# GpSimd's weight splits issued as four operations of a quarter slab each

## What was changed

Each of a split's operations over the slab's whole width becomes four over a quarter of it, in the same order: all quarters of the gain product, then all of w_hi, then all of w_lo. The last quarter of each group carries the semaphore increment that the whole operation carried, and the waits are the same. For slabs of 1536 columns a quarter is 384 columns, otherwise 512. Nothing waits between the quarters of a group.

```diff
                 pool.wait_ge(w_staged, n * 32 + 32)
                 if gain is not None:
                     w3 = WST[:].rearrange("p (k n) -> p k n", k=C)
-                    g.tensor_tensor(w3, w3, vec(gain).unsqueeze(2).to_broadcast([P, C, 256]), ALU.mult).then_inc(w_scaled, 1)
+                    for u in range(4):
+                        last = g.tensor_tensor(w3[:, 2 * u:2 * u + 2, :], w3[:, 2 * u:2 * u + 2, :],
+                                               vec(gain)[:, 2 * u:2 * u + 2].unsqueeze(2).to_broadcast([P, 2, 256]), ALU.mult)
+                    last.then_inc(w_scaled, 1)
                     pool.wait_ge(w_scaled, n - S_Q + 1)
                 pool.wait_ge(w_used, n + 1)
-                g.tensor_tensor(WH[s][:, 0:cols], WST[:, 0:cols], ones[:, 0:1].to_broadcast([P, cols]), ALU.mult).then_inc(w_hi, 1)
+                quarter = cols // 4
+                parts = [slice(u * quarter, (u + 1) * quarter) for u in range(4)]
+                for part in parts:
+                    last = g.tensor_tensor(WH[s][:, part], WST[:, part], ones[:, 0:1].to_broadcast([P, quarter]), ALU.mult)
+                last.then_inc(w_hi, 1)
                 pool.wait_ge(w_hi, n + 1)
-                g.tensor_tensor(WL[s][:, 0:cols], WST[:, 0:cols], WH[s][:, 0:cols], ALU.subtract).then_inc(w_split, 1)
+                for part in parts:
+                    last = g.tensor_tensor(WL[s][:, part], WST[:, part], WH[s][:, part], ALU.subtract)
+                last.then_inc(w_split, 1)
```

## The computation

```python
def swiglu_ffn(x, w_gate_up, w_down):
    g, u = jnp.split(x @ w_gate_up, 2, axis=-1)
    return (jax.nn.silu(g) * u) @ w_down

for l in range(DEPTH):                       # DEPTH = 2, D_MODEL = 1024, D_FF = 2816
    xn = rmsnorm(x, norm_mix[l])
    if l < N_A_LAYERS:
        h, s_new = hgrn_mixer(xn, w_in_a[l], lbs[l], gnorm_a[l], w_out_a[l], s0)
    else:
        q = xn @ w_q_b[j]
        ...
        h = o.reshape(...) @ w_out_b[j]
    x = x + h
    x = x + swiglu_ffn(rmsnorm(x, norm_ffn[l]), w_gate_up[l], w_down[l])
    if l == N_A_LAYERS - 1:
        k_sh, v_sh = shared_kv(x, kv_norm, w_kv)
```

## The kernel as it stood

| what | before |
|---|---|
| time, median of 3 (lowest, highest) | 3066.99 us (3066.74, 3067.17) |
| profiled execution, its own time | 3068.63 us |
| span of the profiled execution | 3066.8 us |
| TensorE matmul, busy | 2871.7 us (94%) |
| VectorE, busy | 1322.3 us (43%) |
| GpSimd, busy | 956.9 us (31%), 270 instructions |
| w_hi, 128x2048 (L610) | 101 times, 3680 ns mean |
| w_lo, 128x2048 (L612) | 101 times, 4692 ns mean |
| gain product, 128x2048 (L607) | 12 times, 3730 ns mean |
| GpSimd idle ahead of w_hi, until TensorE frees a buffer (L698) | 1607.1 us |
| chain that ended last | TensorE 85%, VectorE 8%, issue 3%, ScalarE 2%, GpSimd 1% |

### One profiled run, no edit

The page is one execution under the profiler, slowest core; times in us unless marked ns, Lnnn a source line. Parts: engine busy times, 40 slices in busy tenths (PEclk is TensorE's granted clock), DMA queues, the critical chain, the costliest instruction groups (busy, mean ns, idle before and its releaser), DMA issues.

```text
span 3066.8 us, 43328 instructions
## 1 busy us (share of the span) xinstructions
PE 2871.7 (94%) x17949; PEld 2783.2 (91%) x17949; DVE 1322.3 (43%) x2077; ACT 585.0 (19%) x1157; POOL 956.9 (31%) x270
## 2 busy tenths in 40 slices
PE   4999999989899999999989989878969999999998
PEld 3999999989899999999979778757969999999998
DVE  6345555544533333333451554555153333333335
ACT  3122222221300000000120233334031000000003
POOL 3322332213243333433435320221143333433431
PEclk7999999989999999999999999988789999999999
DMA  3111111131111111111121111124311111111111
GB/s 97 35 43 50 50 50 50 47 104 39 42 42 56 42 47 51 42 55 42 56 91 49 51 38 38 46 70 157 119 43 56 42 52 45 42 56 42 42 55 56
DMA packets 201069, 170.82 MB, mean 56 GB/s; under 512 B 6154, under 2 KB 184957, under 8 KB 200894
## 3 DMA queue, kind: packets, MB, share of 16 engines
q1 hardware_dynamic: 160576, 134.30, 14.2%
q10 hardware_dynamic: 40318, 33.92, 3.4%
HBM read 142.86 MB, written 25.33 MB: 55 GB/s over the span
## 4 chain that ended last, share of the span: by engine, by line
PE 85%; DVE 8%; issue 3%; ACT 2%; POOL 1%; PEld 0%; ACTq 0%; DMA 0%; SPq 0%; DVEq 0%; PEldq 0%; POOLq 0%
PE ps L648 24%; PE ps L650 23%; PE ps L649 23%; PE ps L843 3%; PE ps L1067 3%; PE ps L1087 2%; PE ps L1172 2%; DVE hg_k L1846 1%; DVE rstd L1774 1%; DVE act_lo L1779 1%; DVE stats L2047 1%; DVE hg_q L1845 1%; DVE act_lo L1791 1%; PE ps L1135 1%; DVE act_whole L1731 1%
## 5 line engine op out<-in xcount | busy, mean ns | idle before, releaser
L648 PE MATMUL ps<-act_hi,w_hi 128*128 128x344 f32 (+2 forms) x3840 | 1262.8, 329 | 55.4 <-DVE act_lo L1757 15.2
L649 PE MATMUL ps<-act_lo,w_hi 128*128 128x344 f32 (+2 forms) x3840 | 1238.0, 322 | 0.0
L650 PE MATMUL ps<-act_hi,w_lo 128*128 128x344 f32 (+2 forms) x3840 | 1237.5, 322 | 0.0
L610 POOL TENSOR_TENSOR w_hi<-w_stage,ones 128x2048 fp32r<-128x2048 f32 (+1 forms) x105 | 383.4, 3651 | 1654.8 <-PEq L698 1607.1
L648 PEld LDWEIGHTS ps<-act_hi,w_hi 128*128 128x128 f32 x3840 | 733.0, 191 | 66.7 <-issue 43.1
L649 PEld LDWEIGHTS ps<-act_lo,w_hi 128*128 128x128 f32 x3840 | 732.6, 191 | 4.7 <-issue 3.0
L650 PEld LDWEIGHTS ps<-act_hi,w_lo 128*128 128x128 f32 x3840 | 731.9, 191 | 0.0
L612 POOL TENSOR_TENSOR w_lo<-w_stage,w_hi 128x2048 fp32r<-128x2048 f32 (+1 forms) x105 | 488.2, 4650 | 8.3
L1961 DVE TENSOR_TENSOR resid<-resid,ps 128x344 f32<-128x344 f32 x528 | 270.1, 513 | 190.4 <-PE ps L650 189.8
L648 PE MATMUL ps<-h_hi,w_hi 128*128 128x344 f32 x1056 | 340.5, 322 | 10.0 <-DVE resid L1961 10.0
L649 PE MATMUL ps<-h_lo,w_hi 128*128 128x344 f32 x1056 | 338.9, 321 | 0.0
(11 more groups left out here) (257 smaller groups left out, 2291.3 us busy)
## 6 DMA issues: line engine op xcount, KB each, us to landing
w_stage<-in_w_gate_up SPq DMA_DIRECT2D x88, 512.0 KB, 5.0
w_stage<-in_w_down SPq DMA_DIRECT2D x44, 512.0 KB, 4.1
w_stage<-in_w_in_a SPq DMA_DIRECT2D x32, 512.0 KB, 5.2
w_stage<-in_w_kv SPq DMA_DIRECT2D x16, 512.0 KB, 4.4
k_page<-in_cache_k SPq DMA_DIRECT2D x16, 512.0 KB, 4.4
v_page<-in_cache_v SPq DMA_DIRECT2D x16, 512.0 KB, 4.7
w_stage<-in_w_out_b SPq DMA_DIRECT2D x12, 512.0 KB, 4.5
x_spill<-resid ACTq DMA_DIRECT2D x8, 516.0 KB, 2.7
```

The source lines that it names most:

```text
L610: g.tensor_tensor(WH[s][:, 0:cols], WST[:, 0:cols], ones[:, 0:1].to_broadcast([P, cols]), ALU.mult).then_inc(w_hi, 1)
L648: pe.matmul(out, wh, xh, start=first, stop=False)
L649: pe.matmul(out, wh, xl, start=False, stop=False)
L650: return pe.matmul(out, wl, xh, start=False, stop=last)
```

## A guess before measuring

The prediction took TensorE to bound the kernel, busy 2871.7 of 3066.8 us. From 3067 us it took 20 us of recovered idle time and added 2 us for longer splits: 3049 us, range 3025 to 3069 us.

## On the chip

Faster: a run takes 1.2% less time than it did.

With the change the kernel takes 3029.17 us (3026.3 to 3032.32 in four runs) against 3066.86 us before: a ratio of 0.9879, 95% interval 0.9862 to 0.9896. That is 37.7 us less, where 18 were forecast. The time lies within the forecast range (3025 to 3069 us), near its lower end; the direction was right and the gain is twice the forecast one.

What follows compares the result with a forecast made beforehand.

Steps and rivals of the forecast that it cites:

- VectorE and GpSimd take turns of one operation each: At GpSimd's splits: a turn is one whole operation; quarters cut the longest to about 1 us from 3.7 or 4.6.
- quarters might keep the turn through all four for want of a wait between them: Strongest way to no gain: GpSimd holds its turn through four quarters, VectorE waits as before; 3069 us, no separate chance.
- half of 61 us of idle time comes back, less a third, 20 us: TensorE's idle time behind hg_k, act_lo, rstd and smaller groups: half, 30 us, less a third, gives 20 us won.
- The deduction of a third for VectorE's own work: Taken off the 30 us recovered from TensorE's waits, since part of each wait is VectorE's own work; leaves 20 us.
- the longer splits cost 2 us: Six more operations per split reach TensorE only where it waits for w_lo, three times, 11.3 us: about 2 us.
- the forecast 0.6: Lengthening of one split in us: six more operations, at 0.1 us for an operation of one column.

## Afterwards

### Why the prediction's gain was too small

**Main cause.** GpSimd's long operations held up VectorE; VectorE's stall starved TensorE between the score products of the recurrence; and each starvation cost the gap itself, some busy time around it and often a stretch at the lower clock behind it. Quarters made the holds short enough to hide behind TensorE's other matmuls. The period of a head fell from 75.9 to 71.6 us, 30 of the 37.7 us won. With the quarters kept and VectorE's stall put back by reductions whose result nothing reads, TensorE's gaps return (25.7 us of waits for hg_k, against 21.4 before and 5.4 with quarters alone), the period is 76.0 us again and the kernel takes 3061.7 us against 3065.3 for the kernel before on the same chip; with quarters in the recurrence and its output projection alone it takes 3039.3 us.

**That VectorE and GpSimd take turns of one operation each: right.** A VectorE product of 16 columns lasted 3.57 us until w_hi had ended; with quarters it lasts 1.01 us, and the longest product of that line fell from 4.66 to 1.52 us. The Trainium skill, "SBUF — State Buffer", section "Who interferes with whom", says that a VectorE instruction with two SBUF inputs contends with a GpSimd instruction that reads SBUF, that the port pair which they share is an exclusive lock, and that the order of issue decides which of the two blocks. The traces agree: the products that wait have two SBUF inputs, and they last until the GpSimd operation that began before them has ended, while residual adds with one input in PSUM take 513 ns on average before and 512 after.

**That quarters might keep the turn through all four for want of a wait between them: it did not happen.** hg_q, hg_k and a small product in a row each got in after one quarter (1.53, 1.78 and 1.24 us).

**That half of 61 us of idle time comes back, less a third, 20 us: this is the step that failed.** It has three errors.

- The share was not uniform. Of the 21.4 us for hg_k 16.0 came back, of 14.6 for rstd 8.2, of 15.2 for the first norm's act_lo only 0.4. Where TensorE has filler matmuls, a stall that becomes shorter than they last costs nothing at all: in the first seven heads all 15.1 us of waits for hg_k vanished, rather than half. Leaving nearly all of GpSimd's splitting out of the recurrence gained nothing over quarters there (3039.0 against 3039.3 us).
- TensorE's busy time was not in the sum, above all its clock. Behind a gap of 1.08 us TensorE was granted 0.51 of its clock for some 3.4 us. In the heads, TensorE's busy time for the same matmuls fell by 13.3 us, almost as much as the idle time (16.0), and in the first FFN by another 4.6 us. Not all of it is the clock: in a head that had its gaps at a granted clock of 1.00, busy time fell by 0.7 us for the same 518 matmuls, so some 5 us over seven heads have another source, which stays open. The kernel before had a mean granted clock of 0.96, and the view by windows gives it head by head (0.98 in the 76 us that hold this gap, 0.96 in two others).
- The deduction of a third for VectorE's own work had no row behind it.

Up to the last logit product of the attention the gain is 44 us, more than twice the forecast 20.

**That the longer splits cost 2 us: too low.** A split alone took 0.9 us longer, near the forecast 0.6, which had been read from an operation that only sets memory. But quarters also give VectorE's long products places to get in, and the forecast took splits one at a time. Where the attention's output projection meets the second FFN, three splits and the loads between them follow one another, and TensorE waits for them: the splits went from 9.1, 9.1 and 9.2 us to 11.0, 11.0 and 15.0, and the way to TensorE's start on the third slab from 39.5 to 48.2 us. Waits for w_lo grew from 11.3 to 28.0 us in all, partly in place of other waits; the stretch behind the attention's last logit product grew by 7.5 us. With whole operations restored from the output projection on, and quarters left ahead of it, that way took 40.2 us again and the kernel 3023.4 us.

### What to carry to other kernels

Two engines that take turns by whole operations share time by the length of the longest one: cut the operations of the engine that has slack, even without waits between the pieces, until the hold is shorter than the work that the critical engine has in hand. Leave them whole where that engine's own result is waited for, as the other one then gets in between the pieces. Leave them whole, too, where splits and loads follow one another with the critical engine waiting behind. And price a short idle gap of TensorE by the busy time and the granted clock around it, not by its length alone: here 16 us of gaps took another 13 us with them.

### What the runs showed of the hardware

- A TensorE gap of 1.08 us between dense stretches was followed by some 3.4 us at a granted clock of 0.51, beginning 2.2 us after work had resumed. Gaps of the same sum did so in some heads and not in others: with VectorE's stall put back, 0.95, 0.98 and 1.00 in three windows of 75 us with 2.8 us of idle time each, and before the change 1.00 in a head with 2.4 us. Single gaps of 0.8 us a head, in six windows of 73 us, were followed by none.
- VectorE reductions of one SBUF input, put beside GpSimd's splits, did not wait for them. Two of them, at 270.24 and 273.69 us, lay inside a split that ran from 269.73 to 280.32 us and took 2.29 us for 2064 columns and 3.37 for 3096; one of 2064 columns at 299.66 us, clear of the split that had all but ended, took 2.30. The Trainium skill, "SBUF — State Buffer", section "Who interferes with whom", says that such a reduction never contends on this chip; the trace agrees.
- Four GpSimd products of 512 columns took 4.04 us where they were alone, against 3.60 us for one of 2048: 0.15 us for each further instruction.
- Where both engines have work queued, they alternate in both directions: under VectorE's products of 1032 columns the eight quarters of a split took 15.0 us, against 9.1 us where they were alone.
